# An encoder block on one core: gate products and row sums of the output strips behind the next weight split, two opening weight groups one tile sooner, and the second modulation sums behind the fourth group

## The chip, the cores and the metric

The kernel runs on one core of one Trainium2 chip. The metric is the device time of one execution in microseconds (us); the time before is a median of three executions. Engines are named as in the profile: PE is the matrix engine (PEld its weight loads), DVE the vector engine, ACT the scalar engine, POOL the GpSimd engine and SP the engine that issues nearly all loads. Each engine takes its own list of instructions in order and waits for others by semaphores.

## What is computed

One layer of a streaming encoder in float32, for 256 tokens of width 2048 (cut to what matters here):

```python
mod = c @ w_ada[layer] + b_ada[layer]                  # c: (1, 2048), w_ada: (2048, 6 * 2048)
sh1, sc1, gt1, sh2, sc2, gt2 = jnp.split(mod, N_MOD, axis=-1)
h = modulate(rmsnorm(x, g_mix[layer]), sh1, sc1)       # h * (1 + scale) + shift
proj = h @ w_in[layer]
...                                                    # attention ya, retention yr
y = jnp.concatenate([ya, yr], axis=-1) @ w_out[layer]
x = x + gt1[:, None, :] * y
h2 = modulate(rmsnorm(x, g_ffn[layer]), sh2, sc2)
f = jnp.square(jax.nn.relu(h2 @ w1[layer])) @ w2[layer]
x = x + gt2[:, None, :] * f
return rmsnorm(x, g_final)
```

All weights are read from HBM once, some 300 MB in the whole execution.

## The kernel before

**Weight groups.** Every product is worked off in groups of weights: 128 partitions x 2048 floats, 1 MB (groups 0 and 4 have half of that). A group is loaded into one of six slots of `stage`. ACT rounds it to a short float (`round_group`, line 517, into `w_hi`), DVE subtracts that from the loaded weights (`split_group`, line 1307, into `w_lo`; called the split of a group), and PE makes three products from the two parts (`wide_group` lines 928 to 930, `token_group` lines 950 to 952: 24 matmuls of 512 columns; `narrow_group` lines 904 to 906). `w_hi` and `w_lo` have two places each, so that ACT may round group g only when PE has done with group g - 2 (`group_used`). In this document groups are counted as the kernel does, from 0: 0 to 3 open the input projection on the first quarter of the modulated input, 4 opens the second quarter; 43 to 50 are the attention half of the output projection, 51 to 58 its retention half. Of the latter, strip n of the output (512 of 2048 columns) has groups 51 + 2n and 52 + 2n. From group 59 on comes the MLP.

**Tiles.** The modulation `c @ w_ada` is summed while the groups run. A tile is a block of 128 rows of `w_ada`; DVE multiplies it by a column of c and adds it to `acc` (`sum_tile`, line 1231). Tiles 0 to 31 are 512 KB each and carry the shift and scale of the first two quarters; of these DVE sums the odd ones and PE the even ones (`sum_early`, line 818, called by `sum_second`). Tiles 32 on are 1 MB, or 2048 floats per partition, and DVE sums all of them.

**The order of the loads.** `tiles_before(g)` says how many tiles stand ahead of group g in the list `ITEMS`; SP loads that list in order, item i into slot i mod 6, and before each load waits until the item six places ahead in the list has been used (a tile by its sum, a group by its split). DVE walks the same list: the tiles that stand ahead of a group are summed ahead of the split of that group.

**The opening.** Tiles 16 to 31 are loaded between groups 0 to 4. When they are summed, the sums are put across partitions by PE and copied by DVE: `sum_quarters` (line 866, in `finish_second`), a DVE copy (line 1300), `turn_quarters` (line 874), two small DVE operations (lines 1292 and 1293, `take_modulation`). Then the second quarter of the input is modulated by DVE and ACT (lines 1317, 535, 1325), and group 4 (line 904) and group 5 follow on PE. `finish_second` is called inside group 3: `wide_group` has four steps of 12 matmuls, and the quarter sums stand behind the second step, the turn behind the third.

**A strip of the output.** `token_group` leaves the strip's retention half in PSUM. On DVE, `add_projected` adds it to the attention half (line 1481), multiplies by the gate (line 1486, two instructions) and adds the result to x (line 1490, which raises `x_updated`). ACT takes the sums of squares of the new x (`row_squares`, line 573, which waits for `x_updated`) and then copies the next strip's gate from PSUM (`copy_gate`, line 559); PE spreads that gate over the partitions by one small product (`spread_gate`, line 1060) at the end of each strip's second group. ACT's list, which the change leaves as it is, reads for strip n and its next: round of group 54, squares of strip 0, copy of the gate of strip 1, round of 55, round of 56, squares of strip 1, copy, round of 57, and so on.

Of the kernel before, what the change touches and what calls it, by code (L numbers as in the profile page):

```python
# [13 lines left out]
P = 128  # L14
# [3 lines left out]
KT = D // P  # L18
# [48 lines left out]
OPEN = 4  # L67
# [29 lines left out]

def tiles_before(g):

    second = min(KT, (0, 2, 6, 9)[g] if g < OPEN else KT)  # L100
    if g < G_B + 9:
        later = max(0, g - G_B - 1)
    elif g < G_OA + 4:
        later = (g - G_B + 1) * 8 // 9
    else:
        later = (25, 25, 25, 26, 27, 28, 29, 30, 31, 32, 32, 32)[min(g - G_OA - 4, 11)]
    return KT + second + min(KT, max(0, 16 * (g - OPEN) // 15)) + later


# [26 lines left out]
def build(nc, x, c, w_ada, b_ada, g_mix, w_in, beta_attn, sinks, g_ret, w_out, g_ffn, w1, w2,  # L136
          g_final, consts, decay_in, out):
    with ExitStack() as ctx:
# [135 lines left out]
        def group_width(g):  # L274

            j = GROUPS[g][0]
            return JOBS[j][3] // N_GROUPS[j] * (FEAT_COLS if JOBS[j][0] == "feat" else TOK_COLS)
# [9 lines left out]
        def banks(j):  # L287

            if j in (1, 2):
                return [0, 1] if j == 1 else [4, 5]  # L290
            if j in (0, OPEN - 1):
                return [2] if j == 0 else [6, 7]

            if j >= J_MLP:
                return [2 * (j % 2), 2 * (j % 2) + 1]
            return [2 * (j % 2) + (j // 2) % 2] if JOBS[j][0] == "feat" else [2 * (j % 2), 2 * (j % 2) + 1]
# [497 lines left out]
        def _(pe):  # L794
# [68 lines left out]
            def sum_quarters(dst, a, cols, opens):  # L863

                for n in range(4):
                    last = nc.tensor.matmul(dst[32 * n:32 * n + 32, 0:cols], ones[:, 0:32], acc[:, a, n * cols:(n + 1) * cols],
                                            start=opens, stop=True)
                last.then_inc(quarters_summed, 1)

            def turn_quarters(dst, chunks):  # L870

                for m in range(chunks):
                    o = dst[:, 0:4 * chunks].rearrange("p (n m) -> p n m", m=chunks)[:, :, m]
                    last = nc.tensor.matmul(o, early_sums[:, m * P:(m + 1) * P], ident.rearrange("p (n c) -> p n c", c=32)[:, :, 0], start=True, stop=True)
                last.then_inc(mod_summed, 1)
# [4 lines left out]
            pe.wait_ge(mod_ready, 1)  # L880
            sum_second(1)

            def finish_second(k):

                if k == 1:
                    pe.wait_ge(lo_ready, READY[ITEM_OF_TILE[2 * KT - 1]])
                    sum_quarters(ps_job[:, 3, :], 0, 2 * P, False)
                if k == 2:
                    pe.wait_ge(quarters_copied, 1)
                    turn_quarters(ps_job[:, 3, 2 * P:3 * P], 2)  # L890

            def narrow_group(k0, n, ring, bank, first_group, last_group, opening=None):

# [23 lines left out]
                                            stop=(kt == KT - 1))  # L917
                return last

            def wide_group(k0, ring, bank, first_group, last_group, sums_between=False):  # L920

                for k in range(4):
                    a_hi, a_lo = act_hl[:, k0 + k, 0:T], act_hl[:, k0 + k, T:2 * T]
                    for e in range(4):
                        o = bank_view(bank + e // 2)[:, e % 2 * T:(e % 2 + 1) * T]
                        ws = slice(k * TOK_COLS + e * P, k * TOK_COLS + (e + 1) * P)
                        opens, closes = first_group and k == 0 and e % 2 == 0, last_group and k == 3
                        nc.tensor.matmul(o, w_hi[:, ring, ws], a_hi, start=opens, stop=False, skip_group_check=True)  # L928
                        nc.tensor.matmul(o, w_hi[:, ring, ws], a_lo, start=False, stop=False, skip_group_check=True)  # L929
                        last = nc.tensor.matmul(o, w_lo[:, ring, ws], a_hi, start=False, stop=closes, skip_group_check=True)  # L930
                    if sums_between:
                        finish_second(k)
                last.then_inc(group_used, 1)

            def feature_group(k0, ring, pair):
# [126 lines left out]
            for g, (j, q) in enumerate(GROUPS):  # L1062
# [16 lines left out]
                if kind == "feat":  # L1079
                    narrow_group(k0 + group_k * q, group_k, (g - G_MLP) % 2, banks(j)[0], q == 0, q == N_GROUPS[j] - 1, g if g in OPENING else None)  # L1080
                elif kind == "wide":
                    wide_group(k0 + 4 * q, (g - G_MLP) % 2, banks(j)[0], q == 0, q == N_GROUPS[j] - 1, g == OPEN - 1)
                else:
                    token_group(act_hl, k0 + 4 * q, (g - G_MLP) % 2, j % 2, q == 0, q == N_GROUPS[j] - 1, g == G_MLP - 1, g == G_B - 1)
                if g + 2 <= OPEN:
                    sum_second(g + 2)
                if g < 2:
                    turn_normed([6 + g])
                if g == G_B - 2:
# [120 lines left out]
        def _(dve):  # L1210
# [263 lines left out]
            def add_projected(n, j, pair):  # L1474

                s = slice(n * 512, (n + 1) * 512)
                gate_n = tmp.rearrange("p a n -> p (a n)")
                dve.wait_ge(group_used, LAST_GROUP[j] + 1)
                if n == 0:
                    dve.wait_ge(evacuated, J_OR)  # L1480
                nc.vector.tensor_tensor(y_part[:, :, s], y_part[:, :, s], ps_job[:, 2 * pair:2 * pair + 2, :], ALU.add).then_inc(evacuated, 1)
                dve.wait_ge(evacuated, j + 1)
                dve.wait_ge(gate_copied, n + 1)
                steps[0] += 1
                for t in range(TT):
                    last = nc.vector.tensor_tensor(y_part[:, t, s], y_part[:, t, s], gate_n, ALU.mult)
                    if t == 0:
                        last.then_inc(vec_step, 1)
                link(last)
                nc.vector.tensor_tensor(x_sb[:, :, s], x_sb[:, :, s], y_part[:, :, s], ALU.add).then_inc(x_updated, TT)  # L1490
# [16 lines left out]

            for g, (j, q) in enumerate(GROUPS):
                for i in range(ITEM_OF_GROUP[g - 1] + 1 if g else 0, ITEM_OF_GROUP[g]):
                    if g and ITEMS[i][0] == "tile" and ITEMS[i][1] not in PE_TILES:  # L1510
                        sum_tile(ITEMS[i][1])
                    elif g and ITEMS[i][1] % 2:
                        add_rows(ITEMS[i][1] // 2)
# [5 lines left out]
                if g in OPENING[1:]:  # L1519
                    open_segment(OPENING.index(g))  # L1520
                elif g:
                    split_group(g, ITEM_OF_GROUP[g] % SLOTS, (g - G_MLP) % 2, g + 1, group_width(g))
                if pair_at(g, 8) is not None:
                    attention_tail(pair_at(g, 8))
                if g - 2 in LAST_GROUP[J_B:J_OA] and g - 2 != LAST_GROUP[J_V]:
                    take_out(LAST_GROUP.index(g - 2))
                if g - 1 in LAST_GROUP[J_OR:]:
                    take_out(LAST_GROUP.index(g - 1))
                if g == G_B - 1:
                    copy_quarters(2, ps[:, 3, :], 4 * P)  # L1530
                    take_modulation(2)
                    modulate_first(2)
# [267 lines left out]
```

## Time and profile before

| | |
|---|---|
| median of three executions | 1181.32 us (1177.2 to 1184.33) |
| the profiled execution, its own time | 1183.92 us |
| its span, from the first to the last instruction | 1182.1 us |
| PE busy | 1136.6 us, 96% of the span |
| DVE busy | 794.5 us, 67% |
| ACT busy | 491.1 us, 42% |
| granted clock of PE, mean over the span | 0.987 |

The profile is of one execution. Busy shares are means over stages that have different limits, so what counts is which wait ends last in the stage in question. Start times below are us from the start of the span; the bracket at the end of a timeline row is the idle time of the engine before that instruction and what ended it. The granted clock is 1.00 or 0.50 at any moment (2.4 or 1.2 GHz); a figure between is a mean over a stretch.

### The profile page before, as it was taken

To read this page: it belongs to the slowest core of one execution; us is meant where nothing else is said; L and a number is where in the kernel's file an instruction comes from. 1 tells how busy PE (TensorE), PEld (TensorE's weight loads), DVE (VectorE), ACT (ScalarE), POOL (GpSimd) and SP (SyncE) were. 2 spreads that over 40 slices of the span, in tenths; PEclk is the share of its full clock that TensorE was granted. 3 is DMA by queue.
4 is the path that set the end of the run, shared out by engine and by line. 5 is a ranking of instruction groups with operands and counts; after the bars stand their busy time and mean duration, and the time that the engine had idled before them with its cause. 6 is when DMAs were issued, how large, how long until landed. Compare 5 with 4: busy or idle time off the path is not lost.

```text
span 1182.1 us, 15892 instructions
## 1 busy us (share of the span) xinstructions
PE 1136.6 (96%) x6339; PEld 959.3 (81%) x6339; DVE 794.5 (67%) x674; ACT 491.1 (42%) x501; POOL 21.2 (2%) x27
## 2 busy tenths in 40 slices
PE   3879999999999989999999999999999999999996
PEld 1769989888778768888888888888888888888885
DVE  2677889987878878866655556555556565565675
ACT  2424454545524535444333444333443333444451
POOL 2000010000000000000000000000000000000000
PEclk9989999999999988999999999999999999999999
DMA  9999989999997856766666566666676666665541
GB/s 351 372 354 395 379 314 348 337 401 372 378 404 255 303 178 213 249 206 243 228 230 197 178 214 247 216 240 183 184 220 234 230 231 185 188 195 183 181 170 72
DMA packets 156748, 303.10 MB, mean 256 GB/s; under 512 B 5424, under 2 KB 73632, under 8 KB 148128
## 3 DMA queue, kind: packets, MB, share of 16 engines
q1 hardware_dynamic: 155248, 298.08, 71.9%
q10 hardware_dynamic: 832, 2.93, 0.6%
q0 software_dynamic: 624, 1.48, 0.3%
q8 instruction: 31, 0.51, 0.2%
q14 instruction: 13, 0.11, 0.0%
HBM read 300.36 MB, written 2.10 MB: 256 GB/s over the span
## 4 chain that ended last, share of the span: by engine, by line
PE 90%; DVE 4%; DMA 4%; ACT 1%; issue 1%; SPq 0%; DVEq 0%; ACTq 0%
PE ps_job L913 20%; PE ps_job L950 14%; PE ps_job L951 14%; PE ps_job L952 14%; PE ps_job L916 10%; PE ps_job L928 3%; PE ps_job L929 3%; PE ps_job L930 3%; DMA stage<-in_w_ada 2%; DMA stage<-in_w_in 1%; DVE w_lo L1307 1%; PE ps L1017 1%; DVE acc L1231 1%; PE ps_job L1195 1%; PE ps_job L1194 1%; PE ps_job L1193 1%
## 5 line engine op out<-in xcount | busy, mean ns | idle before, releaser
L1307 DVE TENSOR_TENSOR w_lo<-stage,w_hi 128x2048 fp32r<-128x2048 f32 x180 | 412.4, 2291 | 226.3 <-ACT w_hi L517 225.7
L517 ACT ACTIVATE w_hi<-stage 128x2048 fp32r<-128x2048 f32 (+1 forms) x183 | 348.6, 1905 | 490.9 <-PE ps_job L952 292.8
L913 PE MATMUL ps_job<-act_hl,w_hi 128*128 128x512 f32 x1024 | 322.1, 396 | 1.5 <-DVE w_lo L1307 1.1
L916 PEld LDWEIGHTS ps_job<-act_hl,w_lo 128*128 128x128 f32 x1024 | 192.4, 188 | 45.5
L916 PE MATMUL ps_job<-act_hl,w_lo 128*128 128x256 f32 x1024 | 201.2, 278 | 0.0
L950 PE MATMUL ps_job<-w_hi,hid_hl 128*128 128x512 f32 x480 | 188.0, 392 | 0.0
L951 PE MATMUL ps_job<-w_lo,hid_hl 128*128 128x512 f32 x480 | 186.8, 389 | 0.0
L952 PE MATMUL ps_job<-w_hi,hid_hl 128*128 128x512 f32 x480 | 186.8, 389 | 0.0
L913 PEld LDWEIGHTS ps_job<-act_hl,w_hi 128*128 128x128 f32 x1024 | 156.1, 189 | 2.4 <-DVE w_lo L1307 1.3
L1231 DVE SCALAR_TENSOR_TENSOR acc<-stage,small,acc 128x2048 f32<-128x2048 f32 (+1 forms) x56 | 123.0, 2196 | 7.3 <-DMA stage<-in_w_ada 3.6
L950 PE MATMUL ps_job<-w_hi,act_hl 128*128 128x512 f32 x256 | 104.8, 409 | 4.6 <-DVE w_lo L1307 4.6
L950 PEld LDWEIGHTS ps_job<-w_hi,hid_hl 128*128 128x128 f32 x480 | 90.1, 188 | 19.4 <-issue 0.7
L951 PEld LDWEIGHTS ps_job<-w_lo,hid_hl 128*128 128x128 f32 x480 | 90.1, 188 | 19.0 <-issue 0.7
L952 PEld LDWEIGHTS ps_job<-w_hi,hid_hl 128*128 128x128 f32 x480 | 90.1, 188 | 18.8
L952 PE MATMUL ps_job<-w_hi,act_hl 128*128 128x512 f32 x256 | 101.0, 395 | 0.0
L951 PE MATMUL ps_job<-w_lo,act_hl 128*128 128x512 f32 x256 | 101.0, 395 | 0.0
L928 PE MATMUL ps_job<-act_hl,w_hi 128*128 128x256 f32 x320 | 92.5, 289 | 2.7 <-DVE w_lo L1307 2.7
L929 PE MATMUL ps_job<-act_hl,w_hi 128*128 128x256 f32 x320 | 91.2, 285 | 0.0
L930 PE MATMUL ps_job<-act_hl,w_lo 128*128 128x256 f32 x320 | 91.1, 285 | 0.0
L583 ACT ACTIVATE tmp<-ps_job 128x512 f32<-128x512 f32 x32 | 19.1, 598 | 119.3 <-PE ps_job L916 119.3
L928 PEld LDWEIGHTS ps_job<-act_hl,w_hi 128*128 128x128 f32 x320 | 62.0, 194 | 7.9 <-issue 3.5
L950 PEld LDWEIGHTS ps_job<-w_hi,act_hl 128*128 128x128 f32 x256 | 48.9, 191 | 21.4 <-DVE w_lo L1307 6.5
(220 smaller groups left out, 1032.9 us busy)
## 6 DMA issues: line engine op xcount, KB each, us to landing
stage<-in_w SPq DMA_DIRECT2D x128, 1024.0 KB, 5.4
stage<-in_w_ada SPq DMA_DIRECT2D x64, 1024.0 KB, 8.2
stage<-in_w_in SPq DMA_DIRECT2D x41, 1024.0 KB, 8.7
stage<-in_w_ada SPq DMA_DIRECT2D x32, 512.0 KB, 6.9
stage<-in_w_out SPq DMA_DIRECT2D x16, 1024.0 KB, 7.0
gate_rows<-in_w_ada SPq DMA_DIRECT2D x16, 1024.0 KB, 7.0
x_sb<-in_x ACTq DMA_DIRECT2D x1, 2048.0 KB, 13.2
out_y<-f_acc SPq DMA_DIRECT2D x3, 512.0 KB, 2.7
```

Source lines behind the costliest of these rows:

```text
L517: nc.scalar.activation(w_hi[:, ring, 0:width], stage[:, slot, 0:width], ACT.Copy).then_inc(hi_ready, 1)
L583: nc.scalar.activation(tmp[:, :, :], ps_job[:, 2 * pair:2 * pair + 2, T:2 * T], ACT.Copy).then_inc(cross_copied, 1)
L913: nc.tensor.matmul(ps_job[:, 2 * pair + e, :], w_hi[:, ring, ws], act_hl[:, kt, :], start=(kt == 0), stop=False)
L916: last = nc.tensor.matmul(ps_job[:, 2 * pair + e, T:2 * T], w_lo[:, ring, ws], act_hl[:, kt, 0:T], start=False, stop=(kt == KT - 1))
L928: nc.tensor.matmul(o, w_hi[:, ring, ws], a_hi, start=opens, stop=False, skip_group_check=True)
L929: nc.tensor.matmul(o, w_hi[:, ring, ws], a_lo, start=False, stop=False, skip_group_check=True)
L930: last = nc.tensor.matmul(o, w_lo[:, ring, ws], a_hi, start=False, stop=closes, skip_group_check=True)
L950: nc.tensor.matmul(o, a_hi, wh, start=first_group and k == 0, stop=False)
L951: nc.tensor.matmul(o, a_hi, wl, start=False, stop=False)
L952: last = nc.tensor.matmul(o, a_lo, wh, start=False, stop=last_group and k == 3)
L1231: nc.vector.scalar_tensor_tensor(out=acc[:, a, 0:cols], in0=stage[:, item % SLOTS, 0:cols], scalar=vec_T[:, V_C + k:V_C + k + 1], in1=acc[ ...
L1307: nc.vector.tensor_tensor(w_lo[:, ring, 0:width], stage[:, slot, 0:width], w_hi[:, ring, 0:width].bitcast(F32), ALU.subtract).then_inc(lo_ ...
```

## The change

Three things change. In the opening, `tiles_before` lets group 2 stand one tile earlier in the list (5 tiles of the second segment ahead of it and no longer 6) and group 3 too (8 and no longer 9). `finish_second` stands behind the whole of group 3 and no longer between its steps. In the output strips, the gate products and the addition to x of strips 0 and 1 are taken out of `add_projected` into `gate_projected`, which is called after the split of the next strip's second group; tiles that stood ahead of a strip's second group are summed right behind the split of its first, ahead of `add_projected`; and the table of `tiles_before` leaves later places to tiles 76 to 79.

```diff
--- before.py
+++ after.py
@@ -97,13 +97,13 @@
 
 def tiles_before(g):
 
-    second = min(KT, (0, 2, 6, 9)[g] if g < OPEN else KT)
+    second = min(KT, (0, 2, 5, 8)[g] if g < OPEN else KT)
     if g < G_B + 9:
         later = max(0, g - G_B - 1)
     elif g < G_OA + 4:
         later = (g - G_B + 1) * 8 // 9
     else:
-        later = (25, 25, 25, 26, 27, 28, 29, 30, 31, 32, 32, 32)[min(g - G_OA - 4, 11)]
+        later = (25, 25, 25, 26, 27, 28, 28, 29, 29, 30, 30, 32)[min(g - G_OA - 4, 11)]
     return KT + second + min(KT, max(0, 16 * (g - OPEN) // 15)) + later
 
 
@@ -880,14 +880,12 @@
             pe.wait_ge(mod_ready, 1)
             sum_second(1)
 
-            def finish_second(k):
-
-                if k == 1:
-                    pe.wait_ge(lo_ready, READY[ITEM_OF_TILE[2 * KT - 1]])
-                    sum_quarters(ps_job[:, 3, :], 0, 2 * P, False)
-                if k == 2:
-                    pe.wait_ge(quarters_copied, 1)
-                    turn_quarters(ps_job[:, 3, 2 * P:3 * P], 2)
+            def finish_second():
+
+                pe.wait_ge(lo_ready, READY[ITEM_OF_TILE[2 * KT - 1]])
+                sum_quarters(ps_job[:, 3, :], 0, 2 * P, False)
+                pe.wait_ge(quarters_copied, 1)
+                turn_quarters(ps_job[:, 3, 2 * P:3 * P], 2)
 
             def narrow_group(k0, n, ring, bank, first_group, last_group, opening=None):
 
@@ -917,7 +915,7 @@
                                             stop=(kt == KT - 1))
                 return last
 
-            def wide_group(k0, ring, bank, first_group, last_group, sums_between=False):
+            def wide_group(k0, ring, bank, first_group, last_group):
 
                 for k in range(4):
                     a_hi, a_lo = act_hl[:, k0 + k, 0:T], act_hl[:, k0 + k, T:2 * T]
@@ -928,8 +926,6 @@
                         nc.tensor.matmul(o, w_hi[:, ring, ws], a_hi, start=opens, stop=False, skip_group_check=True)
                         nc.tensor.matmul(o, w_hi[:, ring, ws], a_lo, start=False, stop=False, skip_group_check=True)
                         last = nc.tensor.matmul(o, w_lo[:, ring, ws], a_hi, start=False, stop=closes, skip_group_check=True)
-                    if sums_between:
-                        finish_second(k)
                 last.then_inc(group_used, 1)
 
             def feature_group(k0, ring, pair):
@@ -1079,11 +1075,13 @@
                 if kind == "feat":
                     narrow_group(k0 + group_k * q, group_k, (g - G_MLP) % 2, banks(j)[0], q == 0, q == N_GROUPS[j] - 1, g if g in OPENING else None)
                 elif kind == "wide":
-                    wide_group(k0 + 4 * q, (g - G_MLP) % 2, banks(j)[0], q == 0, q == N_GROUPS[j] - 1, g == OPEN - 1)
+                    wide_group(k0 + 4 * q, (g - G_MLP) % 2, banks(j)[0], q == 0, q == N_GROUPS[j] - 1)
                 else:
                     token_group(act_hl, k0 + 4 * q, (g - G_MLP) % 2, j % 2, q == 0, q == N_GROUPS[j] - 1, g == G_MLP - 1, g == G_B - 1)
                 if g + 2 <= OPEN:
                     sum_second(g + 2)
+                if g == OPEN - 1:
+                    finish_second()
                 if g < 2:
                     turn_normed([6 + g])
                 if g == G_B - 2:
@@ -1474,11 +1472,17 @@
             def add_projected(n, j, pair):
 
                 s = slice(n * 512, (n + 1) * 512)
-                gate_n = tmp.rearrange("p a n -> p (a n)")
                 dve.wait_ge(group_used, LAST_GROUP[j] + 1)
                 if n == 0:
                     dve.wait_ge(evacuated, J_OR)
                 nc.vector.tensor_tensor(y_part[:, :, s], y_part[:, :, s], ps_job[:, 2 * pair:2 * pair + 2, :], ALU.add).then_inc(evacuated, 1)
+                if n == STRIPS - 2:
+                    gate_projected(n, j)
+
+            def gate_projected(n, j):
+
+                s = slice(n * 512, (n + 1) * 512)
+                gate_n = tmp.rearrange("p a n -> p (a n)")
                 dve.wait_ge(evacuated, j + 1)
                 dve.wait_ge(gate_copied, n + 1)
                 steps[0] += 1
@@ -1507,6 +1511,8 @@
 
             for g, (j, q) in enumerate(GROUPS):
                 for i in range(ITEM_OF_GROUP[g - 1] + 1 if g else 0, ITEM_OF_GROUP[g]):
+                    if j >= J_OR and q == 1:
+                        continue
                     if g and ITEMS[i][0] == "tile" and ITEMS[i][1] not in PE_TILES:
                         sum_tile(ITEMS[i][1])
                     elif g and ITEMS[i][1] % 2:
@@ -1520,12 +1526,17 @@
                     open_segment(OPENING.index(g))
                 elif g:
                     split_group(g, ITEM_OF_GROUP[g] % SLOTS, (g - G_MLP) % 2, g + 1, group_width(g))
+                if j >= J_OR and q == 0:
+                    for i in range(ITEM_OF_GROUP[g] + 1, ITEM_OF_GROUP[g + 1]):
+                        sum_tile(ITEMS[i][1])
                 if pair_at(g, 8) is not None:
                     attention_tail(pair_at(g, 8))
                 if g - 2 in LAST_GROUP[J_B:J_OA] and g - 2 != LAST_GROUP[J_V]:
                     take_out(LAST_GROUP.index(g - 2))
                 if g - 1 in LAST_GROUP[J_OR:]:
                     take_out(LAST_GROUP.index(g - 1))
+                if g - 2 in LAST_GROUP[J_OR:J_MLP - 2]:
+                    gate_projected(LAST_GROUP.index(g - 2) - J_OR, LAST_GROUP.index(g - 2))
                 if g == G_B - 1:
                     copy_quarters(2, ps[:, 3, :], 4 * P)
                     take_modulation(2)
```

On DVE, the place is the stretch from the tile ahead of group 52 to the addition of strip 1 to x. Before (`acc` rows are tiles 75, 76, 77, 78; `w_lo` rows are the splits of groups 52, 53, 54, 55; `y_part<-y_part,ps_job` is the addition of a strip, `y_part<-y_part,tmp` its gate products, `x_sb` its addition to x):

```order
L1231 SCALAR_TENSOR_TENSOR acc<-stage,small,acc 128x2048
L1307 TENSOR_TENSOR w_lo<-stage,w_hi 128x2048
L1231 SCALAR_TENSOR_TENSOR acc<-stage,small,acc 128x2048
L1307 TENSOR_TENSOR w_lo<-stage,w_hi 128x2048
L1481 TENSOR_TENSOR y_part<-y_part,ps_job 128x2x512
L1486 TENSOR_TENSOR y_part<-y_part,tmp 128x512 x2
L1490 TENSOR_TENSOR x_sb<-x_sb,y_part 128x2x512
L1231 SCALAR_TENSOR_TENSOR acc<-stage,small,acc 128x2048
L1307 TENSOR_TENSOR w_lo<-stage,w_hi 128x2048
L1231 SCALAR_TENSOR_TENSOR acc<-stage,small,acc 128x2048
L1307 TENSOR_TENSOR w_lo<-stage,w_hi 128x2048
```

And now, from the same tile on, past the addition of strip 1 to its addition to x (here `acc` rows are tiles 75, 76, 77; the splits are 52 and 53, then 54, 55, 56):

```order
L1229 SCALAR_TENSOR_TENSOR acc<-stage,small,acc 128x2048
L1305 TENSOR_TENSOR w_lo<-stage,w_hi 128x2048 x2
L1229 SCALAR_TENSOR_TENSOR acc<-stage,small,acc 128x2048
L1478 TENSOR_TENSOR y_part<-y_part,ps_job 128x2x512
L1305 TENSOR_TENSOR w_lo<-stage,w_hi 128x2048
L1490 TENSOR_TENSOR y_part<-y_part,tmp 128x512 x2
L1494 TENSOR_TENSOR x_sb<-x_sb,y_part 128x2x512
L1305 TENSOR_TENSOR w_lo<-stage,w_hi 128x2048
L1229 SCALAR_TENSOR_TENSOR acc<-stage,small,acc 128x2048
L1478 TENSOR_TENSOR y_part<-y_part,ps_job 128x2x512
L1305 TENSOR_TENSOR w_lo<-stage,w_hi 128x2048
L1490 TENSOR_TENSOR y_part<-y_part,tmp 128x512 x2
```

The split of group 54 has moved ahead of strip 0's gate products, and the split of group 55 stands right behind strip 0's addition to x, where a tile, a split and another tile stood between the two.

Further on DVE, from the split of group 57 to that of group 58, there stand before:

```order
L1307 TENSOR_TENSOR w_lo<-stage,w_hi 128x2048 x2
L1481 TENSOR_TENSOR y_part<-y_part,ps_job 128x2x512
L1486 TENSOR_TENSOR y_part<-y_part,tmp 128x512 x2
L1490 TENSOR_TENSOR x_sb<-x_sb,y_part 128x2x512
L1307 TENSOR_TENSOR w_lo<-stage,w_hi 128x2048
```

And now (the first row is the split of 57 alone, the second tiles 78 and 79):

```order
L1305 TENSOR_TENSOR w_lo<-stage,w_hi 128x2048
L1229 SCALAR_TENSOR_TENSOR acc<-stage,small,acc 128x2048 x2
L1478 TENSOR_TENSOR y_part<-y_part,ps_job 128x2x512
L1490 TENSOR_TENSOR y_part<-y_part,tmp 128x512 x2
L1494 TENSOR_TENSOR x_sb<-x_sb,y_part 128x2x512
L1305 TENSOR_TENSOR w_lo<-stage,w_hi 128x2048
```

Two tile sums have moved into this piece; the splits of 56 and 57 no longer follow each other.

On SP, the loads from group 1 to the first tile behind group 4 (`in_w_in` rows are groups 1, 2, 3, 4) stand before as

```order
L349 DMA stage<-in_w_in 128x4x512
L349 DMA stage<-in_w_ada 128x2x512 x4
L349 DMA stage<-in_w_in 128x4x512
L349 DMA stage<-in_w_ada 128x2x512 x3
L349 DMA stage<-in_w_in 128x4x512
L349 DMA stage<-in_w_ada 128x2x512 x7
L349 DMA stage<-in_w_in 128x4x256
```

and now as

```order
L349 DMA stage<-in_w_in 128x4x512
L349 DMA stage<-in_w_ada 128x2x512 x3
L349 DMA stage<-in_w_in 128x4x512
L349 DMA stage<-in_w_ada 128x2x512 x3
L349 DMA stage<-in_w_in 128x4x512
L349 DMA stage<-in_w_ada 128x2x512 x8
L349 DMA stage<-in_w_in 128x4x256
```

Groups 2 and 3 stand one tile earlier each; all 16 tiles still stand ahead of group 4. By the rule of six slots, tile 29 now waits for the split of group 3, which tile 30 did before; tile 30 waits for PE's sum of tile 24, and PE makes that sum behind group 2, where it stood ahead of it.

## Rows read from the trace of the kernel before

**Rows 1.** Page, parts 1 and 2: busy us by engine; GB/s in 40 slices.

```profile
PE 1136.6 (96%) x6339; PEld 959.3 (81%) x6339; DVE 794.5 (67%) x674; ACT 491.1 (42%) x501; POOL 21.2 (2%) x27
...
GB/s 351 372 354 395 379 314 348 337 401 372 378 404 255 303 178 213 249 206 243 228 230 197 178 214 247 216 240 183 184 220 234 230 231 185 188 195 183 181 170 72
```

**Rows 2.** Waits of PE: total us, times, longest us.

```profile
PE ps_job L950 <- DVE w_lo L1307: 4.6, 2, 2.5
PE ps_job L928 <- DVE w_lo L1307: 2.7, 1, 2.7
```

**Rows 3.** Timeline of DVE, strips: start us, us, engine line, operation.

```profile
403.12 2.29 DVE L1307 TENSOR_TENSOR w_lo<-stage,w_hi 128x2048 fp32r<-128x2048 f32 x1 [1.33 <-ACT w_hi L517]
406.55 1.22 DVE L1481 TENSOR_TENSOR y_part<-y_part,ps_job 128x1024 f32<-128x1024 f32 x1 [1.14 <-PE ps_job L952]
407.80 1.29 DVE L1486 TENSOR_TENSOR y_part<-y_part,tmp 128x512 f32<-128x512 f32 x2
409.57 1.23 DVE L1490 TENSOR_TENSOR x_sb<-x_sb,y_part 128x1024 f32<-128x1024 f32 x1 [0.48 <-DVE y_part L1486]
410.72 2.35 DVE L1231 SCALAR_TENSOR_TENSOR acc<-stage,small,acc 128x2048 f32<-128x2048 f32 x1
...
438.48 1.22 DVE L1481 TENSOR_TENSOR y_part<-y_part,ps_job 128x1024 f32<-128x1024 f32 x1 [5.17 <-PE ps_job L952]
```

**Rows 4.** Timeline of ACT, strips, same columns.

```profile
406.60 1.92 ACT L517 ACTIVATE w_hi<-stage 128x2048 fp32r<-128x2048 f32 x1 [3.52 <-PE ps_job L952]
410.83 0.64 ACT L573 ACTIVATE v_ret<-x_sb 128x512 f32<-128x512 f32 x1 [2.31 <-DVE x_sb L1490]
...
412.28 0.58 ACT L559 ACTIVATE tmp<-ps 128x512 f32<-128x512 f32 x1
412.95 1.91 ACT L517 ACTIVATE w_hi<-stage 128x2048 fp32r<-128x2048 f32 x1
```

**Rows 5.** Windows: us, busy by engine, then PE's granted clock, DMA share, GB/s.

```profile
80.60:88.11 7.51, 7.51 (x50) 7.51 (x51) 6.90 (x3) 2.39 (x2) 0.00 (x0) 0.77 1.04 397
...
406.35:412.69 6.34, 6.34 (x27) 4.69 (x25) 5.63 (x5) 3.68 (x6) 0.00 (x0) 1.00 0.46 174
415.32:422.47 7.15, 7.15 (x25) 5.80 (x26) 4.55 (x2) 0.00 (x0) 0.00 (x0) 0.77 0.72 250
...
444.62:450.20 5.58, 5.58 (x25) 4.61 (x25) 5.48 (x7) 1.92 (x1) 0.00 (x0) 1.00 0.78 220
```

**Rows 6.** Timeline of DVE, opening.

```profile
57.79 2.29 DVE L1307 TENSOR_TENSOR w_lo<-stage,w_hi 128x2048 fp32r<-128x2048 f32 x1 [3.85 <-ACT w_hi L517]
...
67.87 1.28 DVE L1231 SCALAR_TENSOR_TENSOR acc<-stage,small,acc 128x1024 f32<-128x1024 f32 x1 [3.62 <-DMA stage<-in_w_ada]
69.92 0.42 DVE L1300 COPY early_sums<-ps_job 128x256 f32<-128x256 f32 x1 [0.76 <-PE ps_job L866]
71.86 0.16 DVE L1292 COPY small<-ps_job 128x4 f32<-128x4 f32 x1 [1.51 <-PE ps_job L874]
```

**Rows 7.** Timeline of SP, opening: the load of tile 30 is issued.

```profile
60.11 0.37 SPq L349 DMA_DIRECT2D stage<-in_w_ada  x1
```

**Rows 8.** Timeline of PE, opening.

```profile
63.83 1.08 PE L818 MATMUL ps_job<-stage,small 128*32 128x256 f32 x8 [1.98 <-DMA stage<-in_w_ada]
...
69.21 0.64 PE L866 MATMUL ps_job<-acc,ones 128*32 128x256 f32 x8 [0.25 <-DVE acc L1231]
...
69.78 0.39 PE L928 MATMUL ps<-act_hl,w_hi 128*128 128x256 f32 x1
...
71.31 0.51 PE L874 MATMUL ps_job<-cst,early_sums 128*128 128x4 f32 x4
...
74.58 0.35 PE L904 MATMUL ps_job<-act_hl,w_hi 128*128 128x256 f32 x1 [1.23 <-DVE act_hl L1325]
...
80.60 0.48 PE L928 MATMUL ps_job<-act_hl,w_hi 128*128 128x256 f32 x1 [2.72 <-DVE w_lo L1307]
```

**Rows 9.** Chain that ended last: start us, us, what; the load of tile 31.

```profile
61.50 6.34 DMA stage<-in_w_ada
```

## The prediction

> **What bounds the kernel now.** I read the page first: PE is busy for 1136.6 of 1182.1 us [rows 1], so time is to be had only where PE waits or runs at its lower clock. The table of PE's waits then names two places that this change touches [rows 2]: two waits for a split by 512-column groups, 4.6 us together, and one for a split by a 256-column group, 2.7 us. The timelines put the first two in the output strips, ahead of groups 54 and 56, and the third ahead of group 5 in the opening [rows 8]. Between these PE goes from group to group, so what the opening and the strips end later or earlier is the change of the whole time.
>
> In the strips DVE and PE are close. A group takes PE 5.58 us, with the gate product ahead of it 6.34 us, at full clock [rows 5]; two groups make 11.9 us. DVE has for them two splits of 2.29, the addition 1.22, the gate products 1.29, the addition to x 1.23 and up to two tiles of 2.35 [rows 3]: 13.0 us. Hence the waits. They cost more than they last: group 54 follows its wait at a mean clock of 0.77 and takes 7.15 us [rows 5], 1.6 more than at 1.00. Group 56 is the same case. The two places cost 4.6 + 2 x 1.6 = 7.8 us; that is the prize in the strips.
>
> **The strips, step by step.** All times are those of the trace before, up to the split of group 53, which nothing ahead of it moves. (An engine starts up to 0.1 us behind what it waits for; I add that.)
> - Split 53 ends at 403.12 + 2.29 = 405.4 [rows 3]. Tile 76 now follows, to 407.85, then the addition of strip 0 (its products were there at 406.5), to 409.05. Round 54 has been over since 406.60 + 1.92 = 408.5 [rows 4], so split 54 ends at 411.3. PE wants it when group 53 ends, at 412.7 [rows 5]: the first wait, 2.5 us, is gone, and so is the lower clock behind it.
> - Strip 0's gate products and addition to x follow: 411.3 to 413.9, where x was ready at 409.57 + 1.23 = 410.8 [rows 3]. The squares of strip 0 stand on ACT ahead of the copy of the next gate and of round 55; that they wait for x is to be seen in ACT's 2.31 us of idleness ended by DVE's x [rows 4]. From the squares' start to the end of round 55 it takes 412.95 + 1.91 - 410.83 = 4.0 us [rows 4]. So round 55 ends at 417.95 and split 55, for which DVE has nothing to do but wait 4.1 us, at 420.3. PE ends group 54 at 418.2 and its gate product at 418.6: **a new wait of 1.7 us ahead of group 55**.
> - DVE: tile 77 to 422.7, strip 1's addition to 423.9, split 56 to 426.15. PE ends group 55 at 426.2: the second old wait is gone.
> - Gate products and x of strip 1 to 428.8, the 4.0 us of ACT to 432.85, split 57 to 435.15. PE has been ready since 426.2 + 5.6, and 0.4 for the gate product, 432.2: **a new wait of 3.0 us ahead of group 57**.
> - Now tiles 78 and 79, 4.75 us, stand behind split 57: to 439.9. The addition of strip 2, gate and x, 3.85 us: to 443.75. Split 58: to 446.05. PE ended group 57 at 441.1, or 442.7 at the lower clock: **a new wait of 3.3 to 4.9 us ahead of group 58**. Before, DVE was idle for 5.17 us in this place [rows 3], since splits 56 and 57 stood together, and group 58 started at 444.62 without a wait [rows 5].
>
> So group 58 starts 446.1 - 444.6 = 1.4 us later than before, in spite of both old waits being gone: DVE does the same work, but stands idle twice for 4.1 us behind ACT's chain. Behind a wait of that length I take the row nearest to it, group 54: 1.6 us of lower clock, where group 58 had none. The strips come to +3.0 us; the bounds are +1.4 (the clock stays up) and +4.6 (the small sums that PE makes next are slowed as well, by as much again). The lower clock of groups 55 and 57, if there is one, is hidden in the waits behind them.
>
> **The opening.** Group 3 stands one tile, 512 KB, earlier in the list; at the 372 GB/s of that slice [rows 1] it lands 1.4 us sooner, and its split, before 57.79 to 60.08 [rows 6], ends at 58.7. That does not start group 3 sooner on PE, for PE first sums tile 30: it waited 1.98 us for its landing, to 63.83, and group 3 began behind that sum, at 64.9 [rows 8]. Tile 30 has the same bytes ahead of it as before. It was issued at 60.11 [rows 7], right behind split 3, and landed 3.7 us later. Now tile 29 goes behind split 3, at 58.7, and lands at 62.4 by the same 3.7 us; tile 30 goes behind PE's sum of tile 24, which now follows group 2. PE reaches group 2 sooner by the sum that has moved, 1.08 us for one such [rows 8], so I put the issue at about 59.8, not past the 60.11 of before; it lands at 63.5 to 63.8. Group 3 starts 0 to 0.3 us sooner; I take 0.2. The Trainium skill, page "DMA: Bandwidth & Descriptors", section "Anatomy of one DMA — SWDGE (gpsimd) path", has 2.0 us and the bytes at 436 GB/s for a load (stated for another issuing engine than here): an estimate by it is 3.2 us, not 3.7, and with it group 3 would start 0.7 sooner and the sum below be 0.5 less. The trace differs, and its 3.7 is used.
>
> Moving the quarter sums behind group 3 costs time. They began at 69.21, 0.25 us after the second of four steps [rows 8]. A step of 12 matmuls is 69.78 to 71.31, of which about 0.1 is the restart behind the sums, so the third and fourth put the sums off by 2.9, less that 0.25: 2.65 us. The turn followed the sums' start by 2.1 us, since a step stood between [rows 8]; now it follows by the sums' 0.64, the copy's 0.42 [rows 6] and starts of 0.1, 1.2 us in all. The turn, and with it line 1292 at 71.86 [rows 6], comes 2.65 - 0.9 = 1.75 later, 1.55 with group 3's 0.2. All up to group 5 hangs on it through DVE: the modulation, group 4 at 74.58, the tile and split for group 5 at 80.60 [rows 8]. What PE no longer has left of group 3 when the turn is done changes nothing, as PE waited behind it anyway. Tile 31, whose sum ended at 69.15 [rows 6], had been the gate of the quarter sums; it lands sooner now, but gates nothing any more.
>
> Group 5 ran at a mean clock of 0.77 behind its wait of 2.72 us and took 7.51 us [rows 5], 1.7 more than at 1.00. The same wait remains, 1.5 later, so by the nearest row the same cost remains. But the clock's fall may come while PE is at group 4, whose end nobody waits for, and then all 1.7 of it is saved. The opening is worth +1.5, bounds -0.2 and +1.5, and +4.1 if tile 30 lands late (below). I take +1.2, nearer the row.
>
> **Sum.** +3.0 + 1.2 = +4.2 us. Against the profiled execution, 1183.92 us (span 1182.1 and 1.8 around it), that is 1188.1. That execution lies 2.6 us above the median of the three runs shown, 1181.32; against the median it is 1185.5, which I forecast.
>
> **Rivals.**
> - *The old waits go and nothing follows.* If x of strips 0 and 1 did not hold up ACT's rounds, -7.8 us and the opening's +1.2 give 1174.7. For it: splits 54 and 56 do stand earlier. Against: ACT's list is unchanged, and round 55 stands behind the squares of strip 0. It decides if round 55 ends before 416.3. Chance 0.07.
> - *The lower clock is spared twice*, at group 5 and at group 58: -0.2 + 1.4 = +1.2, 1182.5; no change that can be told. Chance 0.27.
> - *Tile 30 lands late.* Tile 31, issued at 61.50 into a queue that had nearly run dry, took 6.3 us to land [rows 9], not 3.7. If tile 30 now meets that, since tile 29's later issue lets the queue run dry sooner, group 3 starts 2.6 later: 1185.5 + 2.6 = 1188.1, slower by over half a per cent. It decides from a landing past 65.5 on. Chance 0.2.
> - My forecast, with both new lower-clock stretches or one of them: 0.46.
>
> **How the numbers follow.** About 0.5%, 5.9 us, is what a measurement of this kernel can tell from no change; the three runs shown spread by 0.6%. Forecast and second rival lie within it; a part of the forecast (strips +4.6, opening +1.5, 1187.4) reaches past it. Faster 0.07, same 0.7, slower 0.23. The range runs from 1178 (the second rival, with the runs' own spread) to 1192 (the third, with the same) and leaves 2 in 10, mostly the first rival and late tiles on top of full clock losses. The forecast's own range is 1182 to 1188.
>
> **What would show it.** In the profile of the changed kernel: no wait of PE ahead of groups 54 and 56; waits for a split ahead of 55, 57 and 58 of about 1.7, 3 and 4 us; DVE idle ahead of splits 55 and 57 with ACT's round as the cause; group 58 starting 1 to 2 us later than the 38.3 us that lie between the gate product ahead of group 53 and group 58 before (406.35 and 444.62). In the opening: group 3 within 0.3 us of 64.9, the quarter sums 2.4 us later, groups 4 and 5 some 1.5 later. The prediction is wrong if ACT has rounded group 55 by 416, or if tile 30 lands before 63 or past 65.5.

## The result, and the profile after

The changed kernel takes 1189.39 us (median of six executions, 1188.67 to 1194.21), the one before 1181.28 (six, 1177.2 to 1184.33): a ratio of 1.0069, 95% interval 1.0051 to 1.0087, or 8.2 us slower (6.0 to 10.3). The forecast was 4.2. The profiled execution has a span of 1187.3 us, 5.2 more than the one of [rows 1], which lay 2.6 above its kernel's median. Up to the strips (the gate product ahead of group 53) it is 3.2 longer, from there on 2.0. First come the page's busy times and PE's waits (total, times, longest):

```profile
PE 1136.5 (96%) x6339; PEld 960.4 (81%) x6339; DVE 794.7 (67%) x674; ACT 490.5 (41%) x501; POOL 21.1 (2%) x27
```

```profile
PE ps_job L818 <- DMA stage<-in_w_ada: 14.4, 7, 3.2
...
PE ps_job L946 <- DVE w_lo L1305: 8.1, 3, 5.2
...
PE ps_job L926 <- DVE w_lo L1305: 0.6, 1, 0.6
```

PE does the same work. Its waits for splits in the strips (line 946 was 950) went from 4.6 us in two to 8.1 in three, the one ahead of group 5 (line 926 was 928) from 2.7 to 0.6 [rows 2].

**The strips.** DVE's timeline (splits of 54, 55, 57; tiles 78 and 79; split 58), then ACT's (squares of strip 0, copy of the gate, round of 55, squares of strip 1), then, on PE, the gate product ahead of group 53 and the first matmuls of groups 55, 57 and 58. All of it stands 3.18 us later than in the trace before, since the gate product ahead of group 53 now starts at 409.53 and not at 406.35.

```profile
412.09 2.29 DVE L1305 TENSOR_TENSOR w_lo<-stage,w_hi 128x2048 fp32r<-128x2048 f32 x1
...
420.81 2.29 DVE L1305 TENSOR_TENSOR w_lo<-stage,w_hi 128x2048 fp32r<-128x2048 f32 x1 [3.90 <-ACT w_hi L517]
...
435.31 2.29 DVE L1305 TENSOR_TENSOR w_lo<-stage,w_hi 128x2048 fp32r<-128x2048 f32 x1 [3.89 <-ACT w_hi L517]
437.71 4.81 DVE L1229 SCALAR_TENSOR_TENSOR acc<-stage,small,acc 128x2048 f32<-128x2048 f32 x2
...
446.22 2.28 DVE L1305 TENSOR_TENSOR w_lo<-stage,w_hi 128x2048 fp32r<-128x2048 f32 x1
```

```profile
416.94 0.63 ACT L573 ACTIVATE v_ret<-x_sb 128x512 f32<-128x512 f32 x1 [5.24 <-DVE x_sb L1494]
...
418.39 0.58 ACT L559 ACTIVATE tmp<-ps 128x512 f32<-128x512 f32 x1
418.87 1.91 ACT L517 ACTIVATE w_hi<-stage 128x2048 fp32r<-128x2048 f32 x1
...
431.45 0.63 ACT L573 ACTIVATE v_ret<-x_sb 128x512 f32<-128x512 f32 x1 [7.97 <-DVE x_sb L1494]
```

```profile
409.53 1.02 PE L1056 MATMUL ps<-acc,ones 128*128 128x512 f32 x2
...
423.15 0.50 PE L946 MATMUL ps_job<-w_hi,act_hl 128*128 128x512 f32 x1 [0.82 <-DVE w_lo L1305]
...
437.66 0.50 PE L946 MATMUL ps_job<-w_hi,act_hl 128*128 128x512 f32 x1 [2.10 <-DVE w_lo L1305]
...
448.56 0.80 PE L946 MATMUL ps_job<-w_hi,act_hl 128*128 128x512 f32 x1 [5.17 <-DVE w_lo L1305]
```

The squares wait for x, the round stands behind them, and DVE is idle for 3.9 us ahead of splits 55 and 57. No wait stands ahead of groups 54 and 56. Three new ones stand ahead of 55, 57 and 58: 0.8, 2.1 and 5.2 us. Group 58 starts 39.03 us behind the gate product, where it was 38.27 [rows 5].

**Clock.** Windows of groups 3, 4, 5 and 58 and of the small sums behind it, up to the MLP's first product (us, busy by engine, PE's granted clock, DMA share, GB/s):

```profile
67.25:74.72 7.47, 7.47 (x48) 7.34 (x48) 1.29 (x1) 1.06 (x1) 0.00 (x0) 0.76 1.03 380
79.28:85.30 6.02, 5.42 (x24) 5.17 (x24) 5.62 (x4) 3.05 (x4) 0.00 (x0) 0.57 1.01 362
85.30:91.20 5.90, 5.90 (x49) 5.90 (x50) 5.74 (x3) 1.89 (x2) 0.00 (x0) 1.00 0.96 324
448.56:456.30 7.74, 7.74 (x25) 6.18 (x26) 6.29 (x8) 2.62 (x4) 0.00 (x0) 0.70 0.86 270
456.30:464.87 8.57, 8.57 (x58) 8.31 (x56) 5.39 (x16) 5.17 (x10) 0.61 (x1) 0.71 0.84 296
```

Group 58 took 7.74 us at a mean clock of 0.70, where it had taken 5.58 at 1.00; group 5 took 5.90 at 1.00, where it had taken 7.51 at 0.77 [rows 5]. The lower clock moved off group 5 onto group 4 (0.57), whose end nobody waits for. The small sums took 8.57 us. In the kernel before, the first half of group 3, group 4 and the small sums read (the sums took 9.55 us):

```profile
64.91:69.21 4.30, 4.05 (x25) 3.84 (x24) 1.28 (x1) 0.04 (x1) 0.00 (x0) 0.75 0.94 292
74.58:80.60 6.02, 3.30 (x24) 2.94 (x25) 5.61 (x4) 2.66 (x3) 0.00 (x0) 1.00 1.03 400
450.20:459.75 9.55, 9.55 (x57) 9.29 (x56) 6.00 (x18) 6.18 (x13) 0.61 (x1) 0.64 0.95 366
```

**The opening.** The chain that ended last (start, us, what), from the sums that PE makes behind group 2 to the sum of tile 30, and PE's timeline from there to group 5:

```profile
59.96 0.64 PE ps_job L818 x9
60.60 5.53 DMA stage<-in_w_ada
66.12 0.04 issue
66.17 1.06 PE ps_job L818 x5
```

```profile
66.17 1.08 PE L818 MATMUL ps_job<-stage,small 128*32 128x256 f32 x8 [3.08 <-DMA stage<-in_w_ada]
...
74.72 0.64 PE L866 MATMUL ps_job<-acc,ones 128*32 128x256 f32 x8
75.91 0.61 PE L874 MATMUL ps_job<-cst,early_sums 128*128 128x4 f32 x4 [0.55 <-DVE early_sums L1298]
79.28 0.56 PE L902 MATMUL ps_job<-act_hl,w_hi 128*128 128x256 f32 x1 [2.76 <-DVE act_hl L1323]
...
85.30 0.39 PE L926 MATMUL ps_job<-act_hl,w_hi 128*128 128x256 f32 x1 [0.61 <-DVE w_lo L1305]
```

Tile 30 is issued right behind PE's sum of tile 24 and takes 5.53 us, so its sum starts at 66.17, not 63.83; group 3 starts at 67.25, 2.3 us late; quarter sums, group 4 and group 5 start 5.5, 4.7 and 4.7 us late [rows 8].

### The profile page after: what moved, and what is told of

It is laid out like the page before. It is cut to its first block, busy times and chain, and to the rows that moved or that the text cites. A ratio compares the mean times of both kernels' runs of the same rounds, so it can differ in the third digit from the quotient of the medians.

```text
span 1187.3 us, 15892 instructions
## 1 busy us (share of the span) xinstructions
PE 1136.5 (96%) x6339; PEld 960.4 (81%) x6339; DVE 794.7 (67%) x674; ACT 490.5 (41%) x501; POOL 21.1 (2%) x27
## 4 chain that ended last, share of the span: by engine, by line
PE 91%; DVE 4%; DMA 3%; issue 1%; ACT 1%; ACTq 0%; SPq 0%; DVEq 0%
PE ps_job L911 20%; PE ps_job L946 14%; PE ps_job L948 13%; PE ps_job L947 13%; PE ps_job L914 10%; PE ps_job L926 3%; PE ps_job L928 3%; PE ps_job L927 3%; DMA stage<-in_w_ada 2%; DVE w_lo L1305 1%; PE ps L1013 1%; PE ps L926 1%; DMA cst<-in_consts 1%; PE ps L927 1%; PE ps L928 1%
## 5 line engine op out<-in xcount | busy, mean ns | idle before, releaser
L946 PEld LDWEIGHTS ps_job<-w_hi,act_hl 128*128 128x128 f32 x256 | 48.6, 190 | 25.8 <-DVE w_lo L1305 11.5
```

The costliest lines, as they stand in the source:

```text
L946: nc.tensor.matmul(o, a_hi, wh, start=first_group and k == 0, stop=False)
```

## Experiments

Each time is compared with the kernel before on the same chip; a difference in us is the ratio's distance from 1 times the median before (1182.2 to 1182.6). A time is the median of twelve executions, of six in the last three runs. Four runs took the change apart.

**Strips alone** (opening as before; two lines of the edit):

```diff
+        later = (25, 25, 25, 26, 27, 28, 28, 29, 29, 30, 30, 32)[min(g - G_OA - 4, 11)]
...
+                    gate_projected(LAST_GROUP.index(g - 2) - J_OR, LAST_GROUP.index(g - 2))
...
```

> Only the output strips are changed (the order of DVE's work there and the table of later tiles); the opening is that of the kernel before. First theory (the trace after): groups 54 and 56 start without a wait, but splits 55, 57 and 58 come late, group 58 starts 0.8 to 1.4 us later than before counted from the gate product ahead of group 53, and the lower clock falls on group 58 and not on the small sums behind it: +2 us in all. The prediction's own working: +3.0, bounds +1.4 and +4.6. Rival: the strips take back what they cost by the end and all of the loss is made in the opening: 0.

Measured: 1185.30 us, ratio 1.0025 (1.0012 to 1.0038): +3.0 us (1.4 to 4.5). The rival by which the strips cost nothing falls.

**Opening alone** (strips as before; the main lines):

```diff
-    second = min(KT, (0, 2, 6, 9)[g] if g < OPEN else KT)
+    second = min(KT, (0, 2, 5, 8)[g] if g < OPEN else KT)
...
+                if g == OPEN - 1:
+                    finish_second()
...
```

> Only the opening is changed: groups 2 and 3 one tile earlier in the list, and the second modulation sums behind the whole of group 3. First theory (the trace after): tile 30 lands past 65.5 us, group 3 starts 2 us late, the quarter sums come 4 to 5.5 us late and groups 4 and 5 some 4.5, of which 1.5 comes back through a full clock at group 5: +3 us. The prediction's working: tile 30 lands by 63.8, group 3 0.2 sooner, groups 4 and 5 1.5 later: +1.2. Rival: by the medians the whole change cost 8 us, so if the strips are worth 2, the opening is worth 5 to 6.

Measured: 1185.32 us, 1.0033 (1.0018 to 1.0048): +3.9 us (2.1 to 5.7); the forecast's 1.2 falls, the rival's 5 to 6 lies at the edge. Its profiled execution (1189.0 us, near the slowest of the twelve) has tile 30 later still; the chain's load and PE's row:

```profile
61.27 6.89 DMA stage<-in_w_ada
```

```profile
68.21 1.08 PE L818 MATMUL ps_job<-stage,small 128*32 128x256 f32 x8 [6.13 <-DMA stage<-in_w_ada]
```

**The list alone** (the two numbers, sums between the steps of group 3) and **the sums' place alone**:

> Of the opening only the list of loads is changed (groups 2 and 3 one tile earlier, so that tile 30's load waits for a sum that PE makes behind group 2); the sums stay between the steps of group 3. First theory: the late load is the cause, tile 30 lands past 65.5 and group 3 starts 2 us late: +2 us. The prediction's working: issued by 60.1, landed by 63.8, group 3 0.2 us sooner: -0.2 us. Rival: tile 30 landed late in one execution by chance; here the time would be that of the kernel before.

> Of the opening only the place of the second modulation sums is changed: behind the whole of group 3; the list of loads is that of the kernel before. The prediction's working: group 3 starts where it did (64.8), quarter sums 2.65 us later, the turn and with it groups 4 and 5 1.75 later: +1.75 us, or 0 if the lower clock falls on group 4 and is spared at group 5. First theory: the same, as the late load is the other part's: +1.5 or less. Rival: the place of the sums, and not the load, is what costs, and this alone gives +3 or more.

Measured: the list 1184.25 us, 1.0028 (1.0012 to 1.0043): +3.3 us; the sums 1183.06, 1.0009 (0.9995 to 1.0023): +1.1 us, not to be told from 0; the rival's +3 or more falls. By the medians the list is the larger part, though its own profiled execution, the fastest of its twelve, has tile 30 all but in time:

```profile
64.36 0.64 PE L818 MATMUL ps_job<-stage,small 128*32 128x256 f32 x8 [2.28 <-DMA stage<-in_w_ada]
```

The parts add up: 3.0 + 3.3 + 1.1 = 7.4 of 8.2 us.

**Which place in the list.** One of the two numbers each, nothing else changed:

```diff
-    second = min(KT, (0, 2, 6, 9)[g] if g < OPEN else KT)
+    second = min(KT, (0, 2, 6, 8)[g] if g < OPEN else KT)
```

and, in the second run, (0, 2, 5, 9) in the same line.

> Of the whole change only the place of group 3 in the list is kept (one tile earlier, ahead of tile 24); group 2, the sums and the strips are as before. Tile 24 is then summed behind group 2 and tile 30's load stands behind that sum, as in the changed kernel. First theory (what costs in the list is tile 30's later load): the same +2 to +3 us as with both groups earlier. Rival (group 2's place, with tiles 21 to 24 landing later, is what costs): 0.

> Of the whole change only the place of group 2 in the list is kept (one tile earlier, ahead of tile 21); group 3, the sums and the strips are as before, and tile 30's load waits for the split of group 3 as before. First theory (what costs in the list is tile 30's later load): 0, within 1 us. Rival (group 2's place costs): +2 to +3 us.

Measured: group 3 earlier 1184.97 us, 1.0028 (1.0014 to 1.0042), +3.3 us; group 2 earlier 1181.09, 0.9996 (0.9978 to 1.0013), -0.5 us and not to be told from 0. So it is group 3's place that costs, the one that puts tile 30's load behind tile 29's. PE's sum of tile 30 with the first, then with the second:

```profile
66.47 1.08 PE L818 MATMUL ps_job<-stage,small 128*32 128x256 f32 x8 [4.24 <-DMA stage<-in_w_ada]
```

```profile
64.26 0.64 PE L818 MATMUL ps_job<-stage,small 128*32 128x256 f32 x8 [1.97 <-DMA stage<-in_w_ada]
```

**Tile 30's sum off the path.** The opening of the change, strips as before, and

```diff
-                    if n in PE_TILES and (ITEM_OF_GROUP[g - 1] if g else 0) < ITEM_OF_TILE[n] < ITEM_OF_GROUP[g]:
+                    if n in PE_TILES and n != 2 * KT - 2 and (ITEM_OF_GROUP[g - 1] if g else 0) < ITEM_OF_TILE[n] < ITEM_OF_GROUP[g]:
...
             def finish_second():
 
+                sum_early(2 * KT - 2)
                 pe.wait_ge(lo_ready, READY[ITEM_OF_TILE[2 * KT - 1]])
```

> The opening of the changed kernel with the strips of the one before, and one more edit: PE sums tile 30 behind group 3, ahead of the quarter sums, and no longer ahead of group 3. First theory (the opening lost its time in PE's wait for tile 30): group 3 starts right behind its split, by 61, the quarter sums wait for tile 31 alone and start at 69 to 70, groups 4 and 5 start where they did in the kernel before or up to 0.7 us sooner: 0 to -1 us, 4 below the opening alone. Rival (the place of the quarter sums and what follows it on DVE costs the time): quarter sums and groups 4 and 5 late as before, +3 to +4.

Measured: 1181.01 us, 0.9991 (0.9977 to 1.0005): -1.1 us (-2.7 to 0.6), 5.0 below the opening alone. PE's quarter sums, groups 4 and 5:

```profile
68.45 0.64 PE L866 MATMUL ps_job<-acc,ones 128*32 128x256 f32 x8 [0.80 <-DVE acc L1230]
...
73.01 0.55 PE L903 MATMUL ps_job<-act_hl,w_hi 128*128 128x256 f32 x1 [2.77 <-DVE act_hl L1324]
...
79.47 0.38 PE L927 MATMUL ps_job<-act_hl,w_hi 128*128 128x256 f32 x1 [1.85 <-DVE w_lo L1306]
```

They start 0.8, 1.6 and 1.1 us sooner than before [rows 8], though tile 30 again landed late (65.5). PE's wait for that load was what the list cost.

**The strips: ACT's rounds first.** Strips of the change, opening as before, and on ACT

```diff
-                if j > J_OR and q == 1:
-                    row_squares(j - 1 - J_OR, v_ret[:, 0, 0, :])
-                if j >= J_OR and q == 1:
-                    copy_gate(j - J_OR, j - J_OR + 1)
+                if j > J_OR + 1 and q == 0:
+                    row_squares(j - 2 - J_OR, v_ret[:, 0, 0, :])
+                    copy_gate(j - 1 - J_OR, j - J_OR)
...
```

> The strips of the changed kernel with the opening of the one before, and one more edit: on ACT the squares of strips 0 and 1 and the copy of the next gate stand behind the round of the next strip's first group (55, 57) and no longer ahead of it. First theory (ACT's chain behind x makes the new waits): DVE's 3.9 us of idleness ahead of splits 55 and 57 are gone, groups 54 to 57 run without a wait, tiles 78 and 79 still stand ahead of split 58, which ends at 441 on the clock of the trace before, PE waits some 5 us for it, and group 58 starts 3.4 us sooner than before, 1.6 of it lost to the lower clock: -1.8 to -3.4 us against the kernel before, 5 to 6 below the strips alone. Rival (DVE has simply too much to do in the strips and ACT only fills its idleness): the waits move, and the time stays that of the strips alone, +3.

Measured: 1179.85 us, 0.9977 (0.9968 to 0.9986): -2.7 us, 5.7 below the strips alone. One wait for a split is left in the strips, ahead of group 58:

```profile
PE ps_job L953 <- DVE w_lo L1310: 3.5, 1, 3.5
```

**The strips: tiles as before.** Strips of the change, opening as before, ACT's list unchanged, and the table `later` as before the change:

> The strips of the changed kernel with the opening of the one before, and the table of later tiles as it was before the change (ACT's list unchanged). First theory (two causes, ACT's chain and the two tiles that moved to the last place): waits of 1.7 and 3.0 ahead of groups 55 and 57 stay, since tiles 78 and 79 now lie in DVE's idleness ahead of them, but the wait ahead of group 58 all but goes; group 58 starts at 441.4 to 442.6 on the clock of the trace before: -2 to -3.3 us. Rival (ACT's chain alone is the cause): the tiles' place is worth nothing, +3 as for the strips alone.

Measured: 1180.26 us, 0.9979 (0.9968 to 0.9990): -2.5 us. The waits ahead of 55 and 57 stay, the one ahead of 58 is gone:

```profile
PE ps_job L950 <- DVE w_lo L1307: 2.9, 2, 2.1
```

**Both** edits to the strips (opening as before); then both with the sums behind group 3 and tile 30's sum there as well, once with the list of the change and once with the list of before:

> Both of the edits to the strips: ACT's rounds of 55 and 57 ahead of the squares, and the table of later tiles as before the change; opening as before. First theory: no wait over 0.5 us ahead of groups 54 to 58, all at full clock, group 58 starts at 436.5 on the clock of the trace before, 8 us sooner: -8 us, less what the small sums behind group 58 then wait for. Rival (DVE's total work in the strips is the bound): a wait of some us stays ahead of 58 and the gain is half of that or less.

> The changed kernel with the three further edits together: ACT's rounds of 55 and 57 ahead of the squares, the table of later tiles as before the change, tile 30's sum behind group 3. First theory: the parts measured apart add up, -8.0 and -1.2: -9 us against the kernel before. Rival (a stage that ends sooner meets the next wait): -8 or less.

> As the run before, with the list of the opening's loads as before the change (only the sums and tile 30's sum are behind group 3). First theory (with tile 30's sum behind group 3 the list no longer matters, since the quarter sums wait for tile 31): -9 us, within 1 of the run before. Rival (the list still costs or gains through tile 31): 2 us or more apart.

Measured: both 1174.13 us, 0.9928 (0.9911 to 0.9945), -8.5 us; with the sum and the changed list 1173.44, 0.9932 (0.9908 to 0.9956), -8.0; with the sum and the list of before 1172.09, 0.9928 (0.9907 to 0.9950), -8.5. (The medians themselves lie 8.0, 8.8 and 10.1 us below that of before.) All three beat both kernels; what tile 30's sum and the list add to the strips' gain lies within the intervals. In the run with both edits alone, DVE's splits 55 and 58 now read

```profile
416.31 2.29 DVE L1310 TENSOR_TENSOR w_lo<-stage,w_hi 128x2048 fp32r<-128x2048 f32 x1
...
434.31 2.28 DVE L1310 TENSOR_TENSOR w_lo<-stage,w_hi 128x2048 fp32r<-128x2048 f32 x1
```

with no idleness ahead of either, PE's table of waits has no row of the strips' groups, and group 58 starts at 436.66, 29.91 us behind its gate product (406.75), 8.4 less than before [rows 5].

## Why the prediction came out as it did

The time fell into the range, 3.9 us above the forecast. The strips were right; the opening was not. The range held because it reached past the third rival, the late tile 30: the forecast's own 1182 to 1188 did not hold the 1189.4, and the kernel is slower by more than the 5.9 us that the prediction took as telling; "slower" had a chance of 0.23 there.

- **Old waits gone, new ones ahead of 55, 57 and 58: right.** 1.7, 3.0 and 3.3 to 4.9 us were forecast; 0.8, 2.1 and 5.2 came. DVE stood idle behind ACT for 3.9 us twice, forecast 4.1. Round 55 ended at 420.78, or 417.6 on the clock of before: later than the 416.3 before which it had to end for the first rival, so that rival fell. That ACT's chain and the two tiles in the last place make the loss is shown by taking away either (-5.7 and -5.5 against the strips alone) and both (-11.5).
- **Strips +3.0: right in sum.** Group 58 started 0.8 us later (forecast 1.4) and took 2.2 more behind its wait (forecast 1.6). In the small sums behind it 1.0 us came back; the span behind the gate product grew by 2.0 us in the profile, and the strips alone measured +3.0.
- **Tile 30 lands by 63.8: wrong, and the step that failed.** It was priced with the 3.7 us of the load before, which was the first behind a pause of SP's issues. With the changed order tile 29 is the first (issued 60.19, 3.74 us) and tile 30 the second, like tile 31 before, which took 6.3 [rows 9]. That row was the nearest, and I had left it to a rival with a chance of 0.2. On the page of the kernel before, the 3.7 us are the exception; the line for all loads of this size ends in their median:

```profile
stage<-in_w_ada SPq DMA_DIRECT2D x32, 512.0 KB, 6.9
```

In the six profiles with group 3 earlier in the list tile 30 landed at 64.3 to 68.2, in five of them past the 65.5 of that rival. The list was forecast at -0.2 and measured +3.3. The Trainium skill's 2.0 us and bytes at 436 GB/s (page "DMA: Bandwidth & Descriptors", section "Anatomy of one DMA — SWDGE (gpsimd) path", stated for loads that GpSimd issues and not SP) give an estimate of 3.2 us, which lies still further from the 4.3 to 6.9 of these loads.
- **Group 3's split at 58.7: not in the changed kernel's profile, and without weight.** It ended at 60.2 there, and at 58.2 to 59.7 in the other five profiles with group 3 earlier in the list. Tile 30 landed past the forecast's 63.8 in all six.
- **Sums behind group 3, +1.5: right within its interval** (+1.1, -0.6 to 2.7). In the changed kernel the sums came 5.5 us late, where group 3's 2.3 and the 2.65 of the prediction make 5.0. Group 3 took 7.47 us at a mean clock of 0.76 (first of the windows above), and with the sums' place alone 5.94 at 1.00:

```profile
68.81:74.75 5.94, 5.94 (x52) 5.81 (x48) 1.29 (x1) 1.06 (x1) 0.00 (x0) 1.00 0.96 311
```

That this is the late tile's doing is not shown: the kernel before had the first half of group 3 at 0.75 as well (64.91 to 69.21, above), behind a wait of 1.98 us, and the run with the sums' place alone kept 1.00 behind one of 2.17.

- **The lower clock of group 5: spared**, as the second rival had it for this place, 1.6 us. At group 58 it was not.

So what came was the forecast's strips with the third rival's opening: 1188.1 in the prediction's own figures, 1189.4 measured. What stays open: in one profile with the changed list tile 30 took only 4.3 us, and the load behind it 7.4; why the slow one is at times the second and at times the third behind a pause no run here tells. Nor does any run put ACT's new order alone into the kernel of before, so how much of the 8.5 us gained needs DVE's new order is not known.

## What to carry to other kernels

When an engine's next piece of work is moved ahead, look at what stands behind the moved piece in the lists of the other engines: here a split moved ahead of a strip's gate work held x back, and ACT's next rounding stood behind the squares of x. A load is best priced by a row with the same place behind the last pause of its queue: here the first took 3.6 to 4.9 us and the second 4.3 to 6.9, and the tile that PE waited for should not have been the second. The work displaced to make room belongs in the idle places that the new order itself makes.

## What the runs showed of the hardware

In all 14 profiles the first 512 KB load behind SP's pause, in which it waits for group 3's split, landed 3.6 to 4.9 us after its issue; the next, issued 0.4 to 1.6 us behind it, took longer each time, 4.3 to 6.9. Of six of them:

| profile | first load, us | second load, us |
|---|---|---|
| before | tile 30: 3.7 | tile 31: 6.3 |
| changed kernel | tile 29: 3.7 | tile 30: 5.5 |
| opening alone | tile 29: 3.6 | tile 30: 6.9 |
| list alone | tile 29: 3.9 | tile 30: 4.3 |
| group 3 earlier | tile 29: 3.6 | tile 30: 6.3 |
| group 2 earlier | tile 30: 3.7 | tile 31: 5.7 |

The same opening also differs from one execution to the next: with the list and the sums of before, the gate product ahead of group 53 started between 404.33 and 407.24 us in five profiles. One pair of profiles can't price a change of 1 or 2 us there. The medians of twelve executions, known to 1.1 to 2.1 us, priced the list's 3.3 us, but not the 1.1 us of the sums' place.
